# PEER expert streams: every upward tile in the narrow form, and selection paced by a running account

## The diff under test

All 128 upward tiles take the narrow form; the wide form, the copy of the half, the sum on VectorE and the separate gelu are gone. The gate groups start at tile 60 instead of 72, the far sums stand before tile 20 instead of 24 and 28, and the exponentials of the gates stand before tiles 12 and 52 instead of 16 and 64. The places of the scatters are computed after fewer steps of the choice (`FAR_PLACES_AT`). During the upward tiles `select` replaces `advance`: it is called as often, but with 680 ns instead of 500, and keeps what a call took too much or too little for the next one.

```diff
@@ -44,14 +44,14 @@
 EARLY = 2 * KT
 STREAM = 2 * NKEY
 GROUPS = P // 4
-GROUP_AT = 72
+GROUP_AT = 60
+SELECT_NS = 680
 SCATTERED = T - P
-EXP_AT = (16, 64)
-FAR_PLACES_AT = ((0, 9), (0, 15))
-SUM_AT = (24, 28)
+EXP_AT = (12, 52)
+FAR_PLACES_AT = ((0, 8), (0, 8))
+SUM_AT = (20, 20)
 GATE_PIECE = 4
 ZERO_COLS = 512
-WIDE_TILES = 56
 TAIL_AT = GROUP_AT + GROUPS
 QUERY_SPLIT = (10, 12)
 QUERY_STEPS = (38, 20)
@@ -399,7 +399,7 @@
                  "hot_ready", "hot_used", "g_copied", "hi_done", "lo_done", "w_used",
                  "s_gelu", "a_ready", "ah_done", "al_done")
         s = [{n: sem(f"{n}_{l}") for n in names} for l in range(LAYERS)]
-        for n in ("s_half", "s_sum", "oh_done", "ol_done", "o_used", "yh_done", "yl_done", "xh_done", "xl_done", "gate_max", "gate_exp", "pick_ready", "pick_ps", "far_ps", "far_ready", "far_done", "far_in0", "far_in1",
+        for n in ("oh_done", "ol_done", "o_used", "yh_done", "yl_done", "xh_done", "xl_done", "gate_max", "gate_exp", "pick_ready", "pick_ps", "far_ps", "far_ready", "far_done", "far_in0", "far_in1",
                   "e_act", "e_dve", "eT_ps", "x_done", "key_ps", "key_copied", "sel_ready", "pick_copied"):
             s[0][n] = s[1][n] = sem(n)
         for n in ("cum_ready", "fox_ps", "fox_map", "sub_sq", "sub_ps", "sub_rec", "sub_root", "sub_y", "sub_wide", "mix_ready", "gate_ps"):
@@ -908,20 +908,6 @@
 
             def experts(l):
 
-                def wide(n, r, wait=True):
-
-                    if wait:
-                        pe.wait_ge(s[l]["s_sum"], n - 3 + WIDE_TILES * l)
-                    o = bank[r][:, :]
-                    for h in range(2):
-                        pe.wait_ge(s[l]["hi_done"], 2 * n + h + 1)
-                        pe.wait_ge(s[l]["lo_done"], 2 * n + h + 1)
-                        for k in range(h * KT // 2, (h + 1) * KT // 2):
-                            c = slice(k * P, (k + 1) * P)
-                            mm(o, hi[:, r % 2, c], x_both[:, k].rearrange("p s t -> p (s t)"), k == 0, False)
-                            last = mm(o[:, T:2 * T], lo[:, r % 2, c], x_hi[:, k, :], False, k == KT - 1)
-                        last.then_inc(s[l]["w_used"], 1)
-
                 def up(n, r, wait=True):
 
                     if wait:
@@ -964,20 +950,19 @@
                 pe.wait_ge(s[l]["xh_done"], 2 * (l + 1))
                 pe.wait_ge(s[l]["xl_done"], 2 * (l + 1))
                 for r in range(4):
-                    wide(r, r, False)
+                    up(r, r % 2, r >= 2)
                 with pe.Fori(1, SUM_AT[l] // 4) as i:
                     for r in range(4):
-                        wide(4 * i + r, r)
+                        up(4 * i + r, r % 2)
                 far_sums(l)
-                with pe.Fori(SUM_AT[l] // 4, WIDE_TILES // 4) as i:
+                with pe.Fori(SUM_AT[l] // 4, GROUP_AT // 4 - 1) as i:
                     for r in range(4):
-                        wide(4 * i + r, r)
-                for n in range(WIDE_TILES, GROUP_AT - 2):
-                    up(n, n % 2, n >= WIDE_TILES + 2)
+                        up(4 * i + r, r % 2)
+                for r in range(2):
+                    up(GROUP_AT - 4 + r, r)
                 picks(l)
                 for r in range(2):
                     up(GROUP_AT - 2 + r, r)
-                pe.wait_ge(s[l]["s_sum"], WIDE_TILES * (l + 1))
                 for r in range(4):
                     up(GROUP_AT + r, r % 2)
                     group(r, r, False)
@@ -1241,24 +1226,6 @@
                     c = slice(h * HALF, (h + 1) * HALF)
                     f(hi[:, r % 2, c], raw[:, r, c], ACT.Copy).then_inc(s[l]["hi_done"], 1)
 
-                def half_sum(n, r, round_, wait=True):
-                    act.wait_ge(s[l]["w_used"], 2 * n + 2)
-                    if wait:
-                        act.wait_ge(s_out[r], 16 * round_ + 16 * l * (NKEY // STAGES))
-                    f(work[:, r, :], bank[r][:, T:2 * T], ACT.Copy).then_inc(s[l]["s_half"], 1)
-
-                def sum_gelu(n, r):
-                    act.wait_ge(s[l]["s_sum"], n + 1 + WIDE_TILES * l)
-                    f(work[:, r, :], work[:, r, :], ACT.Gelu).then_inc(s[l]["s_gelu"], 1)
-
-                def wide_step(n, r, round_, wait=True, before=True):
-                    nr, nround = (r + 2) % 4, round_ + (r + 2) // 4
-                    split(n + 2, nr, 0, nround)
-                    half_sum(n, r, round_, wait)
-                    split(n + 2, nr, 1, nround)
-                    if before:
-                        sum_gelu(n - 1, (r + 3) % 4)
-
                 def gelu(n, r, round_, wait=True):
                     act.wait_ge(s[l]["w_used"], 2 * n + 2)
                     if wait:
@@ -1317,21 +1284,15 @@
                 copy_keys(PH - 1)
 
                 for n in range(4):
-                    wide_step(n, n, 0, False, n >= 1)
+                    up_step(n, n, 0, False)
                 def gate_exps(w):
                     act.wait_ge(s[l]["gate_max"], 2 * l + w + 1)
                     c = q_e[:, 1 - w]
                     f(c, c, ACT.Exp).then_inc(s[l]["gate_exp"], 1)
 
-                with act.Fori(1, EXP_AT[0] // 4) as i:
-                    for r in range(4):
-                        wide_step(4 * i + r, r, i)
+                up_steps(4, EXP_AT[0])
                 gate_exps(0)
-                with act.Fori(EXP_AT[0] // 4, WIDE_TILES // 4) as i:
-                    for r in range(4):
-                        wide_step(4 * i + r, r, i)
-                sum_gelu(WIDE_TILES - 1, (WIDE_TILES - 1) % 4)
-                up_steps(WIDE_TILES, EXP_AT[1])
+                up_steps(EXP_AT[0], EXP_AT[1])
                 gate_exps(1)
                 up_steps(EXP_AT[1], GROUP_AT)
                 act.wait_ge(s[l]["pick_copied"], l + 1)
@@ -1776,6 +1737,13 @@
                     while ns > 0:
                         ns -= next(left, ns)
 
+                due = [0]
+
+                def select(ns):
+                    due[0] += ns
+                    while due[0] > 0:
+                        due[0] -= next(left, due[0])
+
                 for u in range(4, 2 + QUERY_SPLIT[l]):
                     for half in range(2):
                         lower_out(l, query_half(u, half))
@@ -1787,19 +1755,13 @@
                         tile = 0 if QUERY_STEPS[l] - n == 8 else 1
                         for half in range(2):
                             lower(tile, tile, half)
-                def sum_halves(n):
-                    dve.wait_ge(s[l]["s_half"], n + 1 + WIDE_TILES * l)
-                    v.tensor_tensor(work[:, n % 4, :], bank[n % 4][:, 0:T], work[:, n % 4, :], ALU.add).then_inc(s[l]["s_sum"], 1)
-
                 for n in range(GROUP_AT - 2):
-                    if 1 <= n <= WIDE_TILES:
-                        sum_halves(n - 1)
                     for half in range(2):
                         lower(n + 2, (n + 2) % 4, half)
                         if l == 0 and half and n % MIX_STEP == 0 and n < MIX_STEP * MIXED_MODS:
                             mixed_modulation(n // MIX_STEP)
                         else:
-                            advance(500)
+                            select(SELECT_NS)
                 for _ in left:
                     pass
                 dve.wait_ge(s[l]["pick_ps"], l + 1)
```

## The computation

```python
def peer(h, w_q, sub_keys, u_tab, v_tab):
    q = jnp.einsum('td,de->te', xt, w_q).reshape(t, PEER_HEADS, 2, PEER_DQ // 2)
    sc = jnp.einsum('thpd,hpnd->thpn', q, sub_keys, preferred_element_type=f32)
    v1, i1 = lax.top_k(sc[:, :, 0], PEER_TOPK)
    v2, i2 = lax.top_k(sc[:, :, 1], PEER_TOPK)
    ...
    top_v, top_pos = lax.top_k(cand, PEER_TOPK)
    eidx = jnp.take_along_axis(cand_idx, top_pos, axis=-1)
    gates = jax.nn.softmax(top_v, axis=-1)
    ...
        a = jnp.einsum('tkd,td->tk', u_tab[ib], xb, preferred_element_type=f32)
        a = jax.nn.gelu(a, approximate=False) * gb
        return jnp.einsum('tk,tkd->td', a.astype(xb.dtype), v_tab[ib])
```

## Where the time went without the edit

| | before |
|---|---|
| median of three runs | 1922.24 us (1921.84 to 1926.18) |
| profiled execution, its time / its span | 1924.84 / 1923.0 us |
| TensorE busy (PE) | 1888.4 us (98%) |
| VectorE busy (DVE) | 1489.1 us (77%) |
| ScalarE busy (ACT) | 1152.9 us (60%) |
| GpSimd busy (POOL) | 446.9 us (23%) |
| chain that ended last, share of TensorE | 94% |

### Its profile

The page is one execution under the profiler, slowest core; times in us unless marked ns, Lnnn a source line. Parts: engine busy times, 40 slices in busy tenths (PEclk is TensorE's granted clock), DMA queues, the critical chain, the costliest instruction groups (busy, mean ns, idle before and its releaser), DMA issues.

```text
span 1923.0 us, 41413 instructions
## 1 busy us (share of the span) xinstructions
PE 1888.4 (98%) x11700; PEld 1682.1 (87%) x11700; DVE 1489.1 (77%) x3813; ACT 1152.9 (60%) x2273; POOL 446.9 (23%) x321
## 2 busy tenths in 40 slices
PE   7999999999999999999999899999999999999998
PEld 6868988899999888888888798889999998888887
DVE  6886899977766888888866568898777467777776
ACT  4474478875555555555555556886655555555554
POOL 0000003766775000000001000056777710000000
PEclk9999999999999999999999999999999999999998
DMA  9746689997789999999963336688777988888884
GB/s 387 289 163 248 236 294 286 264 234 184 176 204 308 351 366 356 364 356 350 317 241 88 132 111 215 214 235 235 198 178 168 222 270 269 263 268 264 263 267 162
DMA packets 251007, 480.77 MB, mean 250 GB/s; under 512 B 57120, under 2 KB 156704, under 8 KB 246960
## 3 DMA queue, kind: packets, MB, share of 16 engines
q1 hardware_dynamic: 205536, 426.21, 66.5%
q0 software_dynamic: 45392, 53.60, 12.2%
HBM read 426.10 MB, written 53.61 MB: 249 GB/s over the span
## 4 chain that ended last, share of the span: by engine, by line
PE 94%; DVE 2%; ACT 2%; DMA 1%; issue 1%; SPq 0%; ACTq 0%; DVEq 0%
PE bank L655 93%; DMA big<-in_w_in 0%; DMA raw<-in_x 0%; PE bank L776 0%; ACT big L1165 0%; DMA raw<-x_store 0%; DVE big L1403 0%; DVE wmod_ring L1403 0%; DVE raw L1395 0%; ACT big L1196 0%; DVE lo L1560 0%; ACT hi L1242 0%; ACT L1266 0%; DVE raw L1403 0%; ACT L1242 0%
## 5 line engine op out<-in xcount | busy, mean ns | idle before, releaser
L1710 DVE TENSOR_TENSOR lo<-raw,hi 128x512 fp32r<-128x512 f32 x1024 | 706.4, 690 | 297.5 <-ACT hi L1242 284.4
L655 PE MATMUL bank<-x_both,hi 128*128 128x256 f32 (+1 forms) x4224 | 926.9, 310 | 6.5 <-issue 2.3
L1242 ACT ACTIVATE hi<-raw 128x512 fp32r<-128x512 f32 x1024 | 643.4, 629 | 385.8 <-PE bank L655 374.5
L655 PEld LDWEIGHTS bank<-x_both,hi 128*128 128x128 f32 x4224 | 686.0, 191 | 51.7 <-ACT big L1155 3.8
L655 PE MATMUL bank<-x_both,lo 128*128 128x256 f32 x2560 | 721.7, 282 | 0.0
L589 POOL DMA_INDIRECT g_store<-far_gate,far_at x256 | 414.2, 1618 | 405.2 <-DVE far_at L1702 246.3
L655 PEld LDWEIGHTS bank<-x_both,lo 128*128 128x128 f32 x2560 | 487.7, 191 | 0.0
L655 PE MATMUL bank<-lo,a_hi 128*128 128x512 f32 x1024 | 398.8, 389 | 0.0
L655 PE MATMUL bank<-hi,a_hi 128*128 128x512 f32 x1024 | 398.8, 389 | 0.0
L655 PE MATMUL bank<-hi,a_lo 128*128 128x512 f32 x1024 | 398.8, 389 | 0.0
L655 PEld LDWEIGHTS bank<-hi,a_lo 128*128 128x128 f32 x1024 | 192.3, 188 | 40.2
(11 more groups left out here) (171 smaller groups left out, 1470.9 us busy)
## 6 DMA issues: line engine op xcount, KB each, us to landing
raw<-in_u SPq DMA_DIRECT2D x256, 512.0 KB
raw<-in_v SPq DMA_DIRECT2D x256, 512.0 KB
wmod_ring<-in_w_mod SPq DMA_DIRECT2D x65, 512.0 KB, 5.3
s_store<-work SPq DMA_DIRECT2D x256, 128.0 KB
wmod_ring<-s_store SPq DMA_DIRECT2D x256, 128.0 KB, 3.6
big<-in_w_q POOLq DMA_DIRECT2D x16, 1024.0 KB, 5.6
g_store<-zero SPq DMA_DIRECT2D x2, 8192.0 KB, 31.9
big<-g_store SPq DMA_DIRECT2D x64, 256.0 KB, 3.8
```

What stands on the lines that cost most here:

```text
L655: return nc.tensor.matmul(o, w, x, start=start, stop=stop, skip_group_check=free)
L1242: f(hi[:, r % 2, c], raw[:, r, c], ACT.Copy).then_inc(s[l]["hi_done"], 1)
L1710: v.tensor_tensor(lo[:, r % 2, c], raw[:, r, c], hi[:, r % 2, c].bitcast(F32), ALU.subtract).then_inc(s[l]["lo_done"], 1)
```

## Timing with the edit

The edit cost 0.65% of the run time.

The changed kernel took 1935.47 us (1932.80 to 1937.43, four runs) against 1922.04 us before. The ratio is 1.0065, with a 95% interval of 1.0051 to 1.0079: about 12.5 us, or 0.65%, slower by the ratio; the two medians lie 13.4 us apart. Timed again in more runs (the last experiment) the ratio was 1.0055 (1.0042 to 1.0069), so 10.6 us. The profiled execution took 1933.96 us, its span 1932.1 us.

What follows compares the result with a forecast made beforehand. TensorE was taken to bound the two upward streams; 112 tiles at 0.065 us more each add 7.3 us, with nothing to win back and perhaps half a microsecond for far sums, giving 1929 us, range 1925 to 1934 us.

Steps and rivals of the forecast that it cites:

- the price of a tile: Upward streams: narrow tile 2.88 us against wide about 2.81, so 112 tiles times 0.065 us add 7.3 us on TensorE.
- The case for no slowdown: Upward streams: price only some 5.8 us, about 2 us idle time gone, ending near 1926 us; chance within 0.3% 0.34.
- its 5.8 us: Price of narrow tiles under equal traffic, from three wide steps at 0.353 us each just before wide tiles give way to narrow.
- its 2 us of idle time: Where wide tiles give way to narrow ones in the upward streams: about 2 us of idle time would go.
- narrow tiles would run free of waits: Upward streams: narrow tiles priced at 2.88 us from 17 steps at 0.360 us each, 392.05 to 398.17 us.
- TensorE bounds the streams: Two upward streams, 128 tiles a layer: TensorE busy 96.00 of 96 us and 139.86 of 140; VectorE holds nothing up.
- scatters that ended earlier: Earlier scatters, like earlier gate groups, move work without shortening TensorE's share; nothing is there to win back.
- Selection at 680 ns: Upward tiles, VectorE: selection takes more per tile, 680 instead of about 530 declared ns a call, paid by the sum's place.
- The half microsecond for the far sums in layer two: Before tile 20, far sums meet a selection ending in VectorE's iteration 19; that may cost half a microsecond.

## Afterwards

### Why the forecast had the cause and the direction right and the size too small

The forecast was 1929 us, 7 us slower, within 1925 to 1934 us; measured were 12.5 us more (1935.5 us) and, in a second timing, 10.6 us more (1933.9 us). So the time lay just outside the range once and at its very edge once.

**The main cause of the slowdown is the third product in each step.** TensorE runs almost without a break in the upward streams (95.3 of 96 us in a stretch of layer one), and a narrow step starts three products of 256 columns in 0.360 us (2.88 us a tile), where a wide step needs 0.347 us for one of 512 and one of 256 (11.10 us for four tiles of eight steps). That is 13 ns more, 8 x 112 times, 12 us at full pace. (In the downward tiles one product of 512 columns starts every 0.227 us; two of 256 columns take 0.240, the same 13 ns more.) The streams, from their first product to the first downward one, grew from 796.2 to 806.6 us, and to 807.2 us in a second trace. With only the wide products put back into the changed kernel it took 1925.1 us, within 0.3% of the kernel before and 9 to 10 us below the changed one; with only the narrow form put into the kernel before it took 1930.7 us against 1923.6 us. The Trainium skill ("TensorE: Matmul & The Clock Gate", section "Back-to-back issue gap") gives gaps of 262 and 518 cycles for isolated products of 256 and 512 columns, from which the split would cost 2.5 ns a step at full clock, an estimate of 2.2 us in all; the trace shows five times that, and the measurement decides.

**The step that failed is the price of a tile: a mean with stalls was set against a pace without any.** The forecast took the 159.55 us of the 56 wide tiles of layer one, less 2 us for the far sums, divided by 56, and set the quotient, 2.81 us, against the 2.88 us of narrow tiles in a stretch without a stall: 0.065 us a tile, 7.3 us in all. Measured, the 112 tiles took 11.8 us more. In layer two wide tiles ran at 2.77 us before the first exponential and at 2.83 us after it, and the exponential itself held them up; with the exponential replaced by gelu, layer two held 2.77 us throughout. At equal terms the price is 0.105 us a tile. The case for no slowdown made the same slip, with 0.353 us a step from three steps of the slower pace (redone, its 5.8 us are 6.0); nor did its 2 us of idle time go with the handover: with the narrow form alone the tiles from 56 on took 0.2 us more in each layer.

**That narrow tiles would run free of waits is the other half of that step.** They use two banks in turn, so a gelu that is late stops the next tile but one: the exponential, 0.31 us long, brought three table loads of 1.28 us, and TensorE's waits for the gelu rose from 1.0 to 2.8 us. Replacing the exponential took 4.0 us off the streams after the change and 3.3 us off those before it. Beside their full pace and the far sums (1.9 us), the first 56 tiles of the two layers lost some 2.3 and 2.6 us before, to the exponential and the slower pace, and 2.0 and 2.8 us after, to two exponentials and the wait of the far sums. The losses are equal within 0.2 us, and so the full price of 12 us shows.

**What was right.** TensorE bounds the streams; the 35 us less on VectorE and 31 us less on ScalarE bought no time on the whole, and neither did scatters that ended earlier. They are not without effect: with the wide products put back into the changed kernel four tiles took 11.10 us even amid table loads, where they had taken 11.31, but longer stops at the exponentials and the far sums took that back (797.1 us of streams against 796.2). Selection at 680 ns found room, VectorE's busy time in layer one's stretch from 300 to 396 us falling from 92.78 to 87.89 us. The half microsecond for the far sums in layer two was 0.8 us in the wait. With the narrow form alone the streams grew by 9.2 us, so by these single traces the new pacing and places cost the remaining 1 to 2 us.

Left open: why two products of 256 columns take 13 ns more than one of 512, and what held the wide tiles of layer one at 11.31 us for four with the exponential replaced. With the narrow form alone the time rose by 7.9 us and the streams by 9.2, so how the 10.6 to 12.5 us divide between the form and the rest of the change is known to some 2 us.

### What to carry to other kernels

Price two forms at the same terms: take both paces from stretches without a stall, or both from stretches with the same ones, and look for a second pace inside a mean before it is multiplied by a hundred tiles. On an engine that has no gaps, split a product only if what it frees lies on the path; here the sum that the split removed had been free. Work taken from engines with room bought no time here, even 35 us of it. And measure a stream by the products of the engine that sets its pace: the reads of the engine behind it hid 2 us at the start.

### What the runs showed of the hardware that was not expected

One exponential inside a run of gelu costs more than its own switch. From the first exponential on, the loop over four tiles loads a table twice in every pass, 2.56 us of ScalarE per 11.3 to 11.5 us, before and after the change, though nothing but copies and gelu is in the loop; with the exponential replaced these loads are gone, and the kernel before took 1916.9 instead of 1923.6 us. The Trainium skill ("ScalarE activation tables: per-element evaluation and per-set limits", section "Table sets in the compiler and the runtime") says that the loads are placed per block; loads that return in every pass of a loop fit that, though no run here shows how they are placed. The same page gives 1283 ns for a load (section "What a function is on this engine"), and the trace agrees with 1.28 us.

The granted clock falls in some executions and not in others, in these traces outside the streams. Stretches of the changed kernel, then of the kernel before (the clock stands before the last two numbers):

```profile
8.00:28.00 20.00, 16.23 (x71) 13.93 (x69) 18.13 (x35) 4.84 (x11) 0.59 (x1) 0.74 1.02 412
168.00:180.00 12.00, 10.60 (x61) 9.02 (x60) 7.65 (x18) 7.98 (x17) 0.00 (x0) 1.00 0.59 211
```

```profile
8.00:28.00 20.00, 15.60 (x63) 13.85 (x63) 17.95 (x35) 4.50 (x10) 0.59 (x1) 1.00 1.03 414
168.00:180.00 12.00, 11.02 (x44) 8.70 (x43) 8.25 (x19) 8.38 (x17) 0.00 (x0) 0.72 0.57 198
```

A mean of 0.74 is a mixture of the two levels, 2.4 and 1.2 GHz. TensorE had gaps before and in both stretches of both kernels (busy 16.23 and 15.60 of 20 us in the first), and yet it fell in one only. Neither stretch holds anything that the change touches, and in a second trace of the changed kernel, unaltered, both are at 1.00. Differences of 2 or 3 us between single traces, outside the stretch under study, say little.
